# Weight ring of a top-2 MoE layer: eight slots of 2 MB dealt in halves become four slots of 4 MB dealt whole

## The chip, the cores and the metric

The kernel runs on one core of one Trainium2 chip. The metric is the device time of one execution in microseconds (us); lower is better. A core has five engines with instruction streams of their own: TensorE (PE, matmuls; its weight loads are listed as PEld), VectorE (DVE), ScalarE (ACT), GpSimd (POOL) and SyncE (SP), which here issues the loads. The loads run on 16 DMA engines from the chip's memory into SBUF, the on-chip store of 128 partitions.

## What is computed

256 tokens of width 2048 pass through one decoder layer: attention and a gated recurrence side by side, an output projection, and then a mixture of experts, in which each of 32 experts is a SwiGLU of width 512 and each token goes to two of them. All is float32. The part that the change touches is, for each expert:

```python
def expert_block(args):
    xb, e = args
    hb = jax.nn.silu(xb @ w1[e]) * (xb @ w3[e])     # w1, w3: 2048 x 512
    return hb @ w2[e]                               # w2: 512 x 2048
```

w1, w3 and w2 of one expert are 4 MB each (4.194 million bytes), so all experts are 384 such MB, or 402.7 million bytes.

## The kernel before

Each engine has one program, written out by hand, and semaphores between them. The first 680 us compute the layers ahead of the experts. Their weights pass through `wslot`, a tile of eight slots of 2 MB (16 KB in each partition), which afterwards holds the experts' weights.

**The experts.** They are taken in eight groups of four (`group(g)`, `q` counts the four). At a group's start PE gathers the group's tokens, 32 for each expert (`gather(0)` and `gather(1)`, L1269), from a one-hot matrix that DVE builds (`onehots`, L1765 and L1769). For each expert, PE multiplies the 32 tokens with w1 and w3 side by side (L1325): the 512 columns are split over four column groups `c` of the array that run at once, and of the 16 rows that each partition holds, rows 0 to 7 come first (`half` 0) and then rows 8 to 15 (`half` 1). ACT and DVE form the gated product (L920, L1806, L1807), PE turns it (L1334), ACT copies it out (L922), and PE multiplies it with w2 (L1347). After four experts PE scatters the results back to the tokens (L1360), and DVE adds them to the residual (L1819). The group loop runs seven times; the last group is written out separately (`closing`), with the work on overflowing experts ahead of it (L1829 to L1837) and the tail behind it.

**The ring.** SP loads an expert in six pieces of 2 MB (`load_expert`, L567): w1 rows 0 to 7 of each partition, w3 rows 0 to 7, then the other half of w1 and of w3, then two halves of w2. A partition's share of w1 or w3 is a run of 16 KB in memory, since w1 is dealt as `(p k)`, 16 neighbouring rows to a partition. w2 is dealt as `(k p)`: a partition's share of a piece is two rows of 8 KB that lie apart. PE counts four quarters for each expert (`quarter_used`: after each half of w1 and w3, after each half of w2), and SP refills a slot as soon as its quarter is counted (`load_next`, L602). SP issues in program order, so a piece that waits holds up those behind it. Eight pieces are loaded ahead of the loop: two during the last projection (L592, L594), the rest when its units come free.

**The end.** The last expert's second half of w2 is split into two loads of 1 MB (L615), so that only a quarter of the w2 matmuls (L1374) is left when the last of them lands.

Of the kernel before, what the change touches and what calls it, by code (L numbers as in the profile page):

```python
# [34 lines left out]
P = 128  # L35
# [3 lines left out]
KD = D // P  # L39
# [25 lines left out]
SLOTS = 8  # L65
LOADS = 6
RING = (4, 6, 0, 1, 2, 3, 5, 7)
CAP = SL
# [76 lines left out]
def hybrid_block(nc, x, w_in, attn_sinks, hgrn_lb_logits, hgrn_norm_g, w_br_attn, w_br_hgrn, w_out,  # L145
# [3 lines left out]
    with ctx:  # L149
# [166 lines left out]
        id_in = sem("id_in")  # L316
        loaded = [sem(f"loaded{s}") for s in range(SLOTS)]
        o_hi_ready = sem("o_hi_ready")
# [84 lines left out]
        scattered = sem("scattered")  # L403
        quarter_used = sem("quarter_used")
        mask_ready = sem("mask_ready")
# [74 lines left out]
        def slot_of(n):  # L480

            return RING[n % SLOTS]

# [39 lines left out]
        def _(sp):  # L523
# [42 lines left out]

            def load_expert(e, s, at, ahead=0):  # L567

                if s < 4:
                    src = (w1_p, w3_p)[s % 2][ahead:NE][bass.ds(e, 1), :, (s // 2) * KS:(s // 2 + 1) * KS, :]  # L570
                    dst = slot(at)
                else:
                    src = w2_k[ahead:NE][bass.ds(e, 1), :, 2 * (s % 2):2 * (s % 2) + 2, :]
                    dst = slot_w2(at)
                sp.dma_start(dst, src.rearrange("a p k n -> (a p) k n")).then_inc(loaded[at], 16)  # L575

            def first_load(at):
                n = RING.index(at)
                load_expert(n // LOADS, n % LOADS, at)

            for n in range(NC * CU):
                c, part = divmod(n, CU)
                sp.wait_ge(unit_used, N_WO + n - UNITS + 1)
                sp.dma_start(w_raw[:, n % UNITS], wo_k[:, part * KU:(part + 1) * KU, c * CH:(c + 1) * CH])\
                    .then_inc(unit_in[n % UNITS], 16)
                if n in (CU - 1, CU):

                    b = n - CU + 1
                    sp.dma_start(resid[:, b, :], x[0, b * P:(b + 1) * P, :]).then_inc(x_in[b], 16)
                if n == 2 * CU - 2:  # L590
                    sp.wait_ge(ohT_done, HEADS + ONE)
                    first_load(4)  # L592
                if n == 3 * CU - 3:
                    first_load(6)  # L594
# [7 lines left out]
            def load_next(e, j):  # L602
# [7 lines left out]
            for j in range(GX * LOADS - SLOTS - 1):  # L610
                load_next(NE - GX, j)
            sp.wait_ge(quarter_used, (NE - GX) * 4 + 4 * 2 + 2)
            at = slot_of(GX * LOADS - 1)
            for k, there in ((2, loaded[at]), (3, last_in)):
                sp.dma_start(slot_w2(at)[:, k % 2, :], w2_k[NE - 1][:, k, :]).then_inc(there, 16)  # L615

# [3 lines left out]
            with sp.If(n_over > 0):  # L620
                with sp.Fori(0, n_over) as j:
                    e = sp.value_load(over_i[0:1, bass.ds(j, 1)], min_val=0, max_val=NE - 1)
                    for s in range(6):
                        if s == 0:
                            sp.wait_ge(oh13_ready, j * TB + ONE)
                        if s == 4:
                            sp.wait_ge(oy_ready, j * 2 * NC + ONE)
                        load_expert(e, s, s)
            for n, (b, c, width) in enumerate(out_parts):
# [49 lines left out]
        def _(act):  # L679
# [226 lines left out]
            def group(g, closing=False):  # L906
# [8 lines left out]
                for q in range(GX):  # L915
                    hp = pair[0][:, q % 2, :]
                    yp = pair[1][:, q % 2, :]
                    act.wait_ge(quarter_used, g * (4 * GX) + (4 * q + 2))
                    act.wait_ge(ghid_ready, g * GX + q + ONE)
                    nc.scalar.activation(geh, hp[:, 0:P], ACT.Tanh, scale=0.5).then_inc(ge_exp, 1)  # L920
# [4 lines left out]
                    act.wait_ge(quarter_used, g * (4 * GX) + (4 * q + 4))  # L925
# [43 lines left out]
        def _(pe):  # L969
# [288 lines left out]
            def wait_load(g, n):  # L1258

                pe.wait_ge(loaded[slot_of(n)], g * (16 * GX * LOADS // SLOTS) + 16 * (n // SLOTS + 1))  # L1260
            def group(g, closing=False):
# [44 lines left out]
                for q in range(GX):  # L1306
# [9 lines left out]
                    for half in range(2):  # L1316
                        for m in range(2):
                            wait_load(g, LOADS * q + 2 * half + m)
                        at, other = slot_of(LOADS * q + 2 * half), slot_of(LOADS * q + 2 * half + 1)
                        for k in range(KS):  # L1320
# [19 lines left out]
                    if closing and q == GX - 1:  # L1340
                        break
                    for k in range(4):
                        if k % 2 == 0:
                            wait_load(g, LOADS * q + 4 + k // 2)
                        at = slot_of(LOADS * q + 4 + k // 2)
                        for c in range(4):
                            last = nc.tensor.matmul(yp[c * SL:(c + 1) * SL, :], ghT[:, k * SL:(k + 1) * SL],  # L1347
                                                    slot_w2(at)[:, k % 2, c * CH:(c + 1) * CH],
                                                    start=(k == 0), stop=(k == 3))
                        if k % 2 == 1:  # L1350
                            last.then_inc(quarter_used, 1)

# [15 lines left out]
            for k in range(4):  # L1368
                if k % 2 == 0:
                    wait_load(GROUPS - 1, GX * LOADS - 2 + k // 2)  # L1370
                if k == 3:
                    pe.wait_ge(last_in, 16)
                for c in range(4):
                    last = nc.tensor.matmul(pair[1][c * SL:(c + 1) * SL, 1, :], ghT[:, k * SL:(k + 1) * SL],  # L1374
                                            slot_w2(slot_of(GX * LOADS - 2 + k // 2))[:, k % 2, c * CH:(c + 1) * CH],
                                            start=(k == 0), stop=(k == 3))
# [9 lines left out]
            with pe.If(n_over > 0):  # L1386
# [13 lines left out]
                with pe.Fori(0, n_over) as e:  # L1400
                    for b in range(TB):
                        pe.wait_ge(hid_ready, e * 2 + b + ONE)
                        for half in range(2):
                            for m in range(2):
                                s = 2 * half + m
                                if b == 0:
                                    pe.wait_ge(loaded[s], e * 16 + 16 * (1 + NE * LOADS // SLOTS))
                                for k in range(KS):
# [4 lines left out]
                    for b in range(TB):  # L1413
# [7 lines left out]
                        for half in range(2):  # L1421
                            if b == 0:
                                pe.wait_ge(loaded[4 + half], e * 16 + 16 * (1 + NE * LOADS // SLOTS))
                        for c in range(NC):
# [7 lines left out]
        def _(dve):  # L1432
# [352 lines left out]
            def group(g, closing=False):  # L1785
# [11 lines left out]
                for q in range(GX):  # L1797
# [7 lines left out]
                    dve.wait_ge(ghT_ready, g * GX + q + ONE)  # L1805
                    link(nc.vector.scalar_tensor_tensor(ghid, geh, 1.0, hp[:, 0:P], ALU.add, ALU.mult))  # L1806
                    nc.vector.tensor_tensor(ghid, ghid, hp[:, P:2 * P], ALU.mult).then_inc(ghid_ready, 1)  # L1807
                    if closing and q == GX - 1:
                        break
                    dve.wait_ge(quarter_used, g * (4 * GX) + (4 * q + 4))  # L1810
                    for c in (2, 3):
# [101 lines left out]
```

## Time and profile before

| | |
|---|---|
| median of three runs | 1621.62 us (1621.53 to 1622.24) |
| the profiled execution | 1620.0 us |
| its span, first to last instruction | 1618.2 us, so 1.8 us lie around it |
| mean granted TensorE clock | 0.911 of 2.4 GHz |
| PE / DVE / ACT busy | 1249.6 / 579.3 / 383.8 us |
| moved by DMA | 526.31 MB, 523.42 MB of it read |

An engine's busy time is the time in which at least one of its instructions ran. PE's share says little by itself, since matmuls are pipelined and PE also waits. Times inside the trace are counted from the first instruction.

### The profile page before, as it was taken

Reading aid. Unit: us, or ns where it says so; the run is one execution under the profiler, and the core shown is the slowest. Engines: PE = TensorE matmul, PEld = TensorE weight load, DVE = VectorE, ACT = ScalarE, POOL = GpSimd, SP = SyncE. Lnnn points to the kernel's source line nnn. Section 1 sums busy time; section 2 is a strip of 40 time slices with the busy share of each in tenths; the row PEclk is TensorE's granted clock in tenths of the full one; section 3 lists DMA queues with packets and bytes.
Section 4 is the critical chain, followed back from the end, with each engine's and each line's share of the span. In section 5 each row is a group of like instructions: output and inputs, shape, how many; then the busy total and the mean of one; then the engine's idle time right before and its main releaser. Section 6 shows DMA issues by size and latency. Waiting matters only on the chain.

```text
span 1618.2 us, 22720 instructions
## 1 busy us (share of the span) xinstructions
PE 1249.6 (77%) x9409; PEld 848.5 (52%) x9409; DVE 579.3 (36%) x992; ACT 383.8 (24%) x549; POOL 15.3 (1%) x49
## 2 busy tenths in 40 slices
PE   7999999999999999875755755855756665755854
PEld 6888888888888888742422422422422422422522
DVE  6766776767767654400200200201101102002012
ACT  6444344443434435310100100100100100100101
POOL 0000000000001000000000000000000000000000
PEclk9999999999999999987978987978987978888888
DMA  7655555555556586999999999999999999999996
GB/s 276 187 174 166 157 175 163 167 172 156 165 174 190 181 309 238 361 400 422 428 425 426 427 425 428 426 424 428 426 426 427 425 427 428 423 428 427 423 427 252
DMA packets 151222, 526.31 MB, mean 325 GB/s; under 512 B 11232, under 2 KB 77056, under 8 KB 117888
## 3 DMA queue, kind: packets, MB, share of 16 engines
q1 hardware_dynamic: 145968, 522.97, 81.9%
q10 hardware_dynamic: 5200, 2.57, 0.5%
q8 instruction: 40, 0.66, 0.2%
q14 instruction: 14, 0.11, 0.0%
HBM read 523.42 MB, written 2.10 MB: 325 GB/s over the span
## 4 chain that ended last, share of the span: by engine, by line
PE 54%; DMA 42%; DVE 2%; issue 1%; SPq 1%; ACT 0%; DVEq 0%; ACTq 0%
DMA wslot<-in_w 42%; PE pair L1011 12%; PE pair L1013 12%; PE pair L1012 12%; PE pair L1325 7%; PE four L1269 2%; PE pair L1347 2%; PE four L1360 1%; PE four L1109 1%; DMA wslot<-in_w_in 1%; SPq L575 0%; PE four L1079 0%; PE four L1113 0%; PE four L1097 0%; DVE resid L1889 0%
## 5 line engine op out<-in xcount | busy, mean ns | idle before, releaser
L1325 PE MATMUL pair<-wslot,gates 128*32 128x256 f32 x4096 | 319.6, 481 | 246.3 <-DMA wslot<-in_w 246.3
L1325 PEld LDWEIGHTS pair<-wslot,gates 128*32 128x32 f32 x4096 | 174.2, 137 | 396.1 <-issue 354.7
L1464 DVE TENSOR_TENSOR w_lo<-wslot,w_hi 128x2048 fp32r<-128x2048 f32 x107 | 244.1, 2288 | 48.4 <-ACT w_hi L701 47.6
L701 ACT ACTIVATE w_hi<-wslot 128x2048 fp32r<-128x2048 f32 x107 | 204.8, 1914 | 148.1 <-DMA wslot<-in_w_in 62.0
L1011 PE MATMUL pair<-w_hi,act_hi 128*128 128x512 f32 x576 | 229.1, 398 | 0.0
L1806 DVE SCALAR_TENSOR_TENSOR qa<-qa,pair 128x128 f32<-128x128 f32 x32 | 9.2, 288 | 611.8 <-ACT qa L920 611.8
L1013 PE MATMUL pair<-w_hi,act_lo 128*128 128x512 f32 x576 | 224.7, 390 | 0.0
L1012 PE MATMUL pair<-w_lo,act_hi 128*128 128x512 f32 x576 | 224.1, 389 | 0.0
L1347 PE MATMUL pair<-wslot,qa 128*32 128x512 f32 x992 | 119.6, 611 | 30.7 <-ACT qa L922 18.0
L920 ACT ACTIVATE qa<-pair 128x128 f32<-128x128 f32 x32 | 8.9, 278 | 516.5 <-PE pair L1325 516.5
L1011 PEld LDWEIGHTS pair<-w_hi,act_hi 128*128 128x128 f32 x576 | 108.2, 188 | 23.3 <-issue 2.7
L1013 PEld LDWEIGHTS pair<-w_hi,act_lo 128*128 128x128 f32 x576 | 108.1, 188 | 23.3
L1012 PEld LDWEIGHTS pair<-w_lo,act_hi 128*128 128x128 f32 x576 | 108.3, 188 | 21.2
L1812 DVE COPY gates<-pair 32x512 f32<-32x512 f32 x62 | 42.9, 691 | 165.1 <-PE pair L1347 164.1
L1347 PEld LDWEIGHTS pair<-wslot,qa 128*32 128x32 f32 x992 | 31.1, 111 | 96.9 <-issue 63.5
L1269 PE MATMUL four<-qa,gates 128*128 128x128 f32 x512 | 65.6, 290 | 16.1 <-DVE qa L1769 10.5
L1269 PEld LDWEIGHTS four<-qa,gates 128*128 128x128 f32 x512 | 62.7, 203 | 25.3 <-DVE resid L1819 14.9
L1011 PE MATMUL pair<-w_hi,o_hi 128*128 128x512 f32 x192 | 75.5, 393 | 0.0
L1012 PE MATMUL pair<-w_lo,o_hi 128*128 128x512 f32 x192 | 74.7, 389 | 0.0
L927 ACT ACTIVATE gates<-pair 32x512 f32<-32x512 f32 x62 | 36.4, 587 | 143.2 <-PE pair L1347 142.4
L1360 PE MATMUL four<-gates,qa 128*128 128x512 f32 x112 | 49.7, 597 | 11.4 <-DVE gates L1812 11.4
L909 ACT ACTIVATE gates<-four 128x512 f32<-128x512 f32 x32 | 19.1, 597 | 149.7 <-PE four L1269 149.7
(263 smaller groups left out, 1043.7 us busy)
## 6 DMA issues: line engine op xcount, KB each, us to landing
wslot<-in_w SPq DMA_DIRECT2D x191, 2048.0 KB, 32.2
wslot<-in_w_in SPq DMA_DIRECT2D x43, 1024.0 KB, 5.1
wslot<-in_w_in SPq DMA_DIRECT2D x128, 256.0 KB, 3.6
wslot<-in_w_out SPq DMA_DIRECT2D x16, 1024.0 KB, 5.0
wslot<-in_w_br_attn SPq DMA_DIRECT2D x8, 1024.0 KB, 5.0
wslot<-in_w_br_hgrn SPq DMA_DIRECT2D x8, 1024.0 KB, 5.0
resid<-in_x SPq DMA_DIRECT2D x4, 512.0 KB, 9.0
resid<-in_x SPq DMA_DIRECT2D x2, 1024.0 KB, 8.3
```

What stands on the lines that cost most here:

```text
L701: nc.scalar.activation(w_hi[u % UNITS][:, :, :], w_raw[:, u % UNITS], ACT.Copy).then_inc(hi_ready, 1)
L909: nc.scalar.activation(xg[:, 4 * j:4 * j + 4, :], four[:, j, :].rearrange("p (k n) -> p k n", n=P), ACT.Copy).then_inc(xg_copied, 1)
L927: nc.scalar.activation(yg[q * SL:(q + 1) * SL, c * CH:(c + 1) * CH], yp[c * SL:(c + 1) * SL, :], ACT.Copy).then_inc(yg_act, 1)
L1011: nc.tensor.matmul(dst[:, b, :], xh, wh, start=(k == first), stop=False)
L1012: nc.tensor.matmul(dst[:, b, :], xh, wl, start=False, stop=False)
L1013: last = nc.tensor.matmul(dst[:, b, :], xl, wh, start=False, stop=(k == end - 1))
L1269: last = nc.tensor.matmul(flat4[:, k * P:(k + 1) * P], hn_k[:, b, k * P:(k + 1) * P], ghs[:, b, :], start=(b == 0), stop=(b == TB - 1))
L1325: last = nc.tensor.matmul(hp[c * SL:(c + 1) * SL, 0:2 * P], xg[:, kk, q * SL:(q + 1) * SL], wslot[:, at:other + 1:other - at, k * CH + c * ...
L1347: last = nc.tensor.matmul(yp[c * SL:(c + 1) * SL, :], ghT[:, k * SL:(k + 1) * SL], slot_w2(at)[:, k % 2, c * CH:(c + 1) * CH], start=(k == ...
L1360: nc.tensor.matmul(four[:, c, :], swT[:, b * P:(b + 1) * P], yg[:, c * CH:(c + 1) * CH], start=True, stop=True).then_inc(back_ready, 1)
L1464: nc.vector.tensor_tensor(w_lo[u % UNITS][:, :, :], w_raw[:, u % UNITS], w_hi[u % UNITS][:, :, :].bitcast(F32), ALU.subtract)\
L1812: nc.vector.tensor_copy(yg[q * SL:(q + 1) * SL, c * CH:(c + 1) * CH], yp[c * SL:(c + 1) * SL, :])\
```

## The change

`wslot` is now used as four slots of 4 MB (`big`), 32 KB in each partition. A load brings a whole w1, w3 or w2 of an expert, in the order w1, w3, w2. `BIG_RING` says which slot the n-th load uses; load n reuses the slot of load n-4. PE counts three parts for each expert (`part_used`): after each half of w1 and w3, and after all of w2. SP refills w1's and w3's slots when both halves are counted, and w2's when w2 is.

w2 is dealt as `(p k)`, four neighbouring rows to a partition, so a partition's share is one run of 32 KB. The hidden units of a partition are then 4p to 4p+3, and to fit them the column group `c` of the w1 and w3 matmuls reads every fourth column, c, c+4, c+8 and so on, in place of a stretch of 128.

The eight loads ahead of the loop, the four that follow them (w3 and w2 of expert 1) and the loads of the last expert are still made in pieces of 2 MB or 1 MB (`load_half`, and the lines behind the loop).

```diff
+BIGS = SLOTS // 2
+LOADS = 3
+BIG_RING = (2, 3, 0, 1)
+PARTS = 3
...
+        w2_p = w2[0].rearrange("e (p k) n -> e p k n", p=P)
+        big = wslot[:, :, :].rearrange("p (s h) n -> p s (h n)", h=2)
...
+            def load_rows(e, part, b, k, n, there, ahead=0):
+                rows = (w1_p, w3_p, w2_p)[part]
+                dst = big[:, b, :].rearrange("p (k n) -> p k n", k=(KD, KD, 4)[part])[:, k:k + n, :]
+                sp.dma_start(dst, rows[ahead:NE][bass.ds(e, 1), :, k:k + n, :].rearrange("a p k n -> (a p) k n")).then_inc(there, 16)
...
+            def load_half(n, h):
+                e, part = divmod(n, LOADS)
+                half = (KS, KS, 2)[part]
+                load_rows(e, part, big_of(n), h * half, half, rest_in[n] if h else loaded[big_of(n)])
...
             for u in range(UNITS):
                 sp.wait_ge(unit_used, N_ALL - UNITS + 1 + u)
-                first_load(u)
-            for at in (5, 7):
-                first_load(at)
...
-                sp.wait_ge(quarter_used, e * 4 + (4 * (j // LOADS) + (1, 1, 2, 2, 3, 4)[j % LOADS]))
-                n = j + SLOTS
-                load_expert(e, n % LOADS, slot_of(n), ahead=n // LOADS)
+                load_half(2 + u // 2, u % 2)
+            for n in (0, 1):
+                load_half(n, 1)
+            for h in range(2):
+                sp.wait_ge(part_used, h + 1)
+                for n in (4, 5):
+                    load_half(n, h)
+
+            def load_next(e, m):
+                done, part = divmod(m + 2, LOADS)
+                sp.wait_ge(part_used, e * PARTS + (done * PARTS + (2, 2, 3)[part]))
+                b = big_of(6 + m)
+                load_rows(e, m % LOADS, b, 0, (KD, KD, 4)[m % LOADS], loaded[b], ahead=2 + m // LOADS)
             with sp.Fori(0, NE - 2 * GX + 1, GX) as e:
-                for j in range(GX * LOADS):
-                    load_next(e, j)
...
+                for m in range(GX * LOADS):
+                    load_next(e, m)
+            for m in range(LOADS):
+                load_next(NE - GX, m)
+            gate, up, down = (big_of(GX * LOADS - LOADS + n) for n in range(LOADS))
+            sp.wait_ge(part_used, (NE - 2) * PARTS)
+            load_rows(NE - 1, 0, gate, 0, KS, loaded[gate])
+            sp.wait_ge(part_used, (NE - 2) * PARTS + 2)
+            load_rows(NE - 1, 1, up, 0, KS, loaded[up])
+            load_rows(NE - 1, 0, gate, KS, KS, rest_in[0])
+            load_rows(NE - 1, 1, up, KS, KS, rest_in[1])
+            load_rows(NE - 1, 2, down, 0, 2, loaded[down])
+            for k, there in ((2, rest_in[2]), (3, last_in)):
+                load_rows(NE - 1, 2, down, k, 1, there)
...
                                 last = nc.tensor.matmul(
                                     hp[c * SL:(c + 1) * SL, 0:2 * P], xg[:, kk, q * SL:(q + 1) * SL],
-                                    wslot[:, at:other + 1:other - at, k * CH + c * P:k * CH + (c + 1) * P],
+                                    big[:, at:other + 1:other - at, kk * CH + c:(kk + 1) * CH:4],
                                     start=(kk == 0), stop=(kk == KD - 1))
-                        last.then_inc(quarter_used, 1)
+                        last.then_inc(part_used, 1)
```

On SP, the loop's body before, for one expert's space (each load 128 partitions by the elements of a partition's share; `quarter_used` is PE's count):

```order
L575 ISA [waits quarter_used]
L575 DMA wslot<-in_w 128x4096
L575 DMA wslot<-in_w 128x4096 [waits quarter_used]
L604 REGISTER_ALU
L575 ISA [waits quarter_used]
L575 DMA wslot<-in_w 128x2x2048
L575 ISA [waits quarter_used]
L575 DMA wslot<-in_w 128x2x2048
L604 REGISTER_ALU
L575 ISA [waits quarter_used]
L575 DMA wslot<-in_w 128x4096
```

and the same place in the changed kernel, where three loads fill the space of one expert, with the loads behind the loop:

```order
L583 ISA [waits part_used]
L583 DMA wslot<-in_w 128x8192
L618 REGISTER_ALU
L583 DMA wslot<-in_w 128x8192 [waits part_used] x2
...
L583 DMA wslot<-in_w 128x8192 [waits part_used] x3
L583 DMA wslot<-in_w 128x4096 [waits part_used] x2
L583 DMA wslot<-in_w 128x4096 x3
L583 DMA wslot<-in_w 128x2048 x2
```

Pieces of 128x4096 and 128x2x2048 have become 128x8192, and the waits ahead of them are fewer and later. On PE, the third expert of a group before (`loaded0` to `loaded7` are the slots' semaphores):

```order
L1325 MATMUL pair<-wslot,gates 32x256 [waits loaded3,loaded2,ghT_copied]
L1325 MATMUL pair<-wslot,gates 32x256 x31
L1325 MATMUL pair<-wslot,gates 32x256 [waits loaded7,loaded5]
L1325 MATMUL pair<-wslot,gates 32x256 x31
L1334 MATMUL pair<-cst,qa 128x128 [waits ghid_ready]
```

and in the changed kernel (`loaded0` to `loaded3` are the four slots):

```order
L1360 MATMUL pair<-wslot,gates 32x256 [waits loaded1,loaded0,ghT_copied]
L1360 MATMUL pair<-wslot,gates 32x256 x63
L1369 MATMUL pair<-cst,qa 128x128 [waits ghid_ready]
```

The wait in the middle is gone, and the first matmul now waits for all of w1 and w3. (The trace records each of these float32 matmuls as two, so a half of 32 is 64 in its rows.)

## Rows read from the trace of the kernel before

**Rows 1.** The page: span; DMA busy share and GB/s in 40 slices.

```profile
span 1618.2 us, 22720 instructions
...
DMA  7655555555556586999999999999999999999996
GB/s 276 187 174 166 157 175 163 167 172 156 165 174 190 181 309 238 361 400 422 428 425 426 427 425 428 426 424 428 426 426 427 425 427 428 423 428 427 423 427 252
```

**Rows 2.** The page: the chain that ended last, by engine.

```profile
PE 54%; DMA 42%; DVE 2%; issue 1%; SPq 1%; ACT 0%; DVEq 0%; ACTq 0%
```

**Rows 3.** Windows: stretch, its length, engines' busy time, granted clock, DMA share, GB/s.

```profile
687.20:690.10 2.90, 2.90 (x41) 2.15 (x34) 0.00 (x0) 0.00 (x0) 0.00 (x0) 1.00 0.33 73
847.58:857.50 9.92, 5.65 (x65) 2.92 (x65) 0.58 (x2) 0.56 (x2) 0.00 (x0) 0.83 1.00 416
857.50:877.08 19.58, 9.53 (x96) 3.76 (x96) 1.38 (x2) 1.17 (x2) 0.00 (x0) 0.83 1.01 430
...
965.60:975.54 9.94, 5.51 (x81) 2.96 (x81) 0.57 (x2) 0.56 (x2) 0.00 (x0) 1.00 1.01 420
...
700.00:1590.00 890.00, 553.51 (x5526) 282.81 (x5522) 112.23 (x232) 71.97 (x158) 0.00 (x0) 0.85 1.01 426
```

**Rows 4.** Timeline of PE at the first expert.

```profile
685.00 3.66 PE L1325 MATMUL pair<-wslot,gates 128*32 128x256 f32 x64
```

**Rows 5.** Timeline of PE through two experts of a group: start, length, idle before.

```profile
820.72 6.42 PE L1325 MATMUL pair<-wslot,gates 128*32 128x256 f32 x64 [3.59 <-DMA wslot<-in_w]
...
829.05 3.64 PE L1347 MATMUL pair<-wslot,qa 128*32 128x512 f32 x32 [0.55 <-ACT qa L922]
840.43 5.11 PE L1325 MATMUL pair<-wslot,gates 128*32 128x256 f32 x64 [7.74 <-DMA wslot<-in_w]
850.25 5.32 PE L1325 MATMUL pair<-wslot,gates 128*32 128x256 f32 x64 [4.71 <-DMA wslot<-in_w]
```

**Rows 6.** Chain from the end of one group to the first expert of the next.

```profile
889.62 1.97 PE pair L1347 x16
...
901.93 3.83 PE four L1269 x32
...
913.35 3.63 PE pair L1325 x64
```

**Rows 7.** The same chain into the closing group.

```profile
1480.22 1.97 PE pair L1347 x16
...
1496.52 6.52 PE four L1269 x32
...
1510.83 3.63 PE pair L1325 x64
```

**Rows 8.** Timeline of PE, two neighbouring matmuls of the projections.

```profile
580.00 0.39 PE L1011 MATMUL pair<-w_hi,o_hi 128*128 128x512 f32 x1
580.23 0.39 PE L1012 MATMUL pair<-w_lo,o_hi 128*128 128x512 f32 x1
```

**Rows 9.** DVE reading SBUF in steps: by line, and one line's min/median/max in ns.

```profile
L1612 DVE TENSOR_REDUCE norm_g<-norm_g 128x128 f32<-128x896 f32 x8 | 14.3, 1785 | 0.3
L1594 DVE TENSOR_TENSOR wslot<-wslot 128x128 f32<-128x128 f32 x8 | 2.3, 290 | 0.0
L1594 DVE TENSOR_TENSOR wslot<-wslot 128x64 f32<-128x64 f32 x8 | 1.8, 219 | 0.0
...
L1591 DVE COPY wslot<-wslot x56: 284/295/325, 114.9 to 477.7; 128x256 f32<-128x256 f32 x56
```

**Rows 10.** Timeline of PE at the end.

```profile
1589.72 5.35 PE L1325 MATMUL pair<-wslot,gates 128*32 128x256 f32 x64 [3.70 <-DMA wslot<-in_w]
...
1596.80 3.76 PE L1374 MATMUL pair<-wslot,qa 128*32 128x512 f32 x32 [0.37 <-ACT qa L922]
```

More of the change, by code:

```diff
@@ L316, in hybrid_block @@
         id_in = sem("id_in")
-        loaded = [sem(f"loaded{s}") for s in range(SLOTS)]
+        loaded = [sem(f"loaded{s}") for s in range(BIGS)]
+        rest_in = [sem(f"rest_in{n}") for n in range(2 * LOADS)]
         o_hi_ready = sem("o_hi_ready")
@@ L403, in hybrid_block @@
         scattered = sem("scattered")
-        quarter_used = sem("quarter_used")
+        part_used = sem("part_used")
         mask_ready = sem("mask_ready")
@@ L607, in _ @@
-            with sp.Fori(0, NE - 2 * GX + 1, GX) as e:
-                for j in range(GX * LOADS):
-                    load_next(e, j)
[L610 to L615, printed above, removed]
+                load_half(2 + u // 2, u % 2)
@@ new lines, in _, with load_expert @@
+            load_rows(NE - 1, 0, gate, KS, KS, rest_in[0])
[3 more added lines that the diff above has]
+                load_rows(NE - 1, 2, down, k, 1, there)
+            def load_expert(e, s):
+                if s < 4:
+                    src = (w1_p, w3_p)[s % 2][bass.ds(e, 1), :, (s // 2) * KS:(s // 2 + 1) * KS, :]
+                    dst = slot(s)
+                else:
+                    src = w2_k[bass.ds(e, 1), :, 2 * (s % 2):2 * (s % 2) + 2, :]
+                    dst = slot_w2(s)
+                sp.dma_start(dst, src.rearrange("a p k n -> (a p) k n")).then_inc(rest_in[s], 16)
@@ L917, in group @@
                     yp = pair[1][:, q % 2, :]
-                    act.wait_ge(quarter_used, g * (4 * GX) + (4 * q + 2))
+                    act.wait_ge(part_used, g * (PARTS * GX) + (PARTS * q + 2))
                     act.wait_ge(ghid_ready, g * GX + q + ONE)
-                    nc.scalar.activation(geh, hp[:, 0:P], ACT.Tanh, scale=0.5).then_inc(ge_exp, 1)
+                    nc.scalar.activation(geh, hp[:, gate_at(q):gate_at(q) + P], ACT.Tanh, scale=0.5).then_inc(ge_exp, 1)
                     act.wait_ge(ghT_ready, g * GX + (q + 1) + ONE)
@@ L1316, in group @@
                     for half in range(2):
-                        for m in range(2):
-                            wait_load(g, LOADS * q + 2 * half + m)
-                        at, other = slot_of(LOADS * q + 2 * half), slot_of(LOADS * q + 2 * half + 1)
+                        for n in (LOADS * q, LOADS * q + 1):
+                            if half == 0:
+                                wait_load(g, n)
+                            elif q < 2:
+                                pe.wait_ge(rest_in[n], 16)
+                            elif closing and q == GX - 1:
+                                pe.wait_ge(rest_in[n % LOADS], 32)
+                        at, other = sorted((big_of(LOADS * q), big_of(LOADS * q + 1)))
                         for k in range(KS):
@@ L1341, in group @@
                         break
+                    at = big_of(LOADS * q + 2)
                     for k in range(4):
-                        if k % 2 == 0:
-                            wait_load(g, LOADS * q + 4 + k // 2)
-                        at = slot_of(LOADS * q + 4 + k // 2)
+                        if k == 0:
+                            wait_load(g, LOADS * q + 2)
+                        if k == 2 and q < 2:
+                            pe.wait_ge(rest_in[LOADS * q + 2], 16)
                         for c in range(4):
                             last = nc.tensor.matmul(yp[c * SL:(c + 1) * SL, :], ghT[:, k * SL:(k + 1) * SL],
-                                                    slot_w2(at)[:, k % 2, c * CH:(c + 1) * CH],
+                                                    big_w2(at)[:, k, c * CH:(c + 1) * CH],
                                                     start=(k == 0), stop=(k == 3))
-                        if k % 2 == 1:
-                            last.then_inc(quarter_used, 1)
+                    last.then_inc(part_used, 1)
                 if not closing:
@@ L1368, in _ @@
             for k in range(4):
-                if k % 2 == 0:
-                    wait_load(GROUPS - 1, GX * LOADS - 2 + k // 2)
+                if k == 0:
+                    wait_load(GROUPS - 1, GX * LOADS - 1)
+                if k == 2:
+                    pe.wait_ge(rest_in[2], 32)
                 if k == 3:
@@ L1422, in _ @@
                             if b == 0:
-                                pe.wait_ge(loaded[4 + half], e * 16 + 16 * (1 + NE * LOADS // SLOTS))
+                                pe.wait_ge(rest_in[4 + half], e * 16 + 32)
                         for c in range(NC):
```

42 lines of the change are left out of this document (16 added, 26 removed).

## The prediction

> **What bounds the kernel now.** I read the page first. From slice 19 on, the DMA engines are busy all the time and move 422 to 428 GB/s [rows 1]; before that PE is the busy one. The chain that ended last is 54% PE and 42% DMA [rows 2]: PE up to the experts, then the weights' arrival. Second, the windows: from 700 to 1590 us the DMA share is 1.01 at 426 GB/s and PE is busy 553 of 890 us [rows 3], so there is no gap to close; what shortens this stage is a cheaper byte, and what lengthens it is any moment without a load under way. The last moment without one is 687.20 to 690.10, share 0.33 [rows 3], at its start: the eight first loads are in, and the next waits for PE's first half, which ends at 685.00 + 3.66 = 688.66 [rows 4]. Packets flow again at 690.1, so from a releasing matmul to the new load's packets it takes 1.5 us. From there the end is that moment, plus the bytes left over the rate, plus the tail.
>
> **Run length.** I cut windows where the loads change from w1 and w3 to w2: w2's 4 MB take 9.92 and 9.94 us in two places, w1 and w3 together 19.58, or 9.79 for each 4 MB [rows 3]. (The GB/s of such short windows are shifted by packets that straddle an edge; the lengths are not.) The two kinds differ in the run: 8 KB and 16 KB. Halving the number of runs saved 0.14 us for 4 MB, so a run costs a fixed bit beside its bytes, and halving once more should save 0.07: 9.72 us at 32 KB. An expert takes 9.93 + 19.58 = 29.51 us now and 3 x 9.72 = 29.16 then, 0.35 less. The loop and the three loads behind it bring 29 experts whole (2 to 30): 29 x 0.35 = 10.2 us. Expert 1's w2 and half of the last one's go from 8 KB to 16 KB runs: 0.14 + 0.07. Together **-10.4 us**. No run of 32 KB is in the trace. Bounds: runs of 32 KB cost what 16 KB ones do (9.79), 29 x 0.14 + 0.2 = -4.3; the fixed cost goes altogether (9.65), 29 x 0.56 = -16; no gain, 0. I take the value on the line through the two measured points.
>
> **The first loads.** Eight pieces of the same size as before, in another order: expert 0's second halves come last instead of third and fourth. They are hidden, since all eight have landed when the queue runs dry at 687.2 and PE's second half comes only after the gather behind 688.66 [rows 3, 4]. The restart hangs on the same PE half as before: **0**. Behind it two pieces are issued after each of PE's halves, as before, and expert 2's w1 after w2 of expert 0, so the queue holds 10 to 20 us of work throughout.
>
> **The coarser ring.** w1's and w3's slots come free together, after both halves. What hides this is the queue: when w3 of an expert lands (call it t), its w2 and the next w1 are still to come, 19.44 us of transfers. The first packet of the load behind comes about 2.7 us before PE sees a landing (w2's packets begin at 847.58, PE is released at 850.25 [rows 3, 5]), and a new load needs 1.5 us. So PE must have used both matrices by t + 19.44 - 2.7 - 1.5 = **t + 15.2**, or the DMA engines stand still. Three places:
>
> Inside a group PE has been waiting, and a first half after a wait takes 5.11 to 6.42 us [rows 5]; the second, with no wait ahead of it, takes 3.66 [rows 4]: t + 8.8 to 10.1. Slack 5 us.
>
> At a group's end w2 follows 1.9 us after the halves (827.14 to 829.05) and takes 3.64 [rows 5], so it ends at t + 14.3 to 15.6. From there to the end of the next group's first pair of halves, through scatter, gather and both halves, it is 891.59 to 916.98, 25.4 us [rows 6]. The next w3 lands at t + 29.16, so its slot comes free 10.5 to 11.9 us after its landing. Slack 3.3 to 4.7 us, six times.
>
> Into the closing group the same way takes 1482.19 to 1514.46, 32.3 us, since the overflow list and a gather of 6.52 us in place of 3.83 lie in it [rows 7]. The slot comes free 17.4 to 18.8 us after its landing: 2.2 to 3.6 us late, once. SP's next two loads, w3 and w2 of expert 29, stand behind that wait, and every later byte moves with them. Before, half of that space was released one half and a gather earlier. I take **+2.8 us**; below it 0, if the 16 engines run dry one after another and the lag is shorter, above it 4.
>
> The last expert's pieces: its w1 half waits for w2 of expert 29, the w3 half for both halves of expert 30. At that wait the queue holds 9.72 + 4.9 us, so PE has until t + 10.4 and needs 8.8 to 10.1: **0**, or 0.5 in a bad case.
>
> The waits of ACT and DVE on PE's count stand at the same matmuls as before, and SP issues half the loads, each well inside a load's 9.7 us: **0**.
>
> **Reading at a step of four.** The 64 matmuls of a half must not take longer for it. Their count, shape and concurrency stay. 64 take 3.66 us, 16 rounds of four column groups [rows 4], so each group's stream reads a column in 3660 / 16 / 256 = 0.89 ns. The projections' matmuls read 512 columns in 0.23 us, 0.45 ns each [rows 8]: PE reads a single stream twice as fast as these float32 streams need it. A stream that needs two accesses where it had one still fits. On DVE, which reads the same memory, the sum L1612 takes its 896 elements at a step of 128 and needs 1.99 ns for each, while L1594 at a step of two needs (290 - 219) / 64 = 1.11 ns; but the copy L1591, whose seven shapes go from runs of one element to runs of 64, lies between 284 and 325 ns for all of them [rows 9]. No row shows a matmul's moving operand at a step. I take **0**. Above: if PE's streams got an element only each 1.99 ns, as L1612 does, a half would take 2.2 times as long; if the four groups had to take turns, 4 times.
>
> One rule speaks against the change. The Trainium skill, Advanced Engine Details and Errata, section SBUF Cachelines, says that full rate needs at least two accesses in a row on the same 16-byte line, and that a new line at each access is penalised. A step of four float32 is just one column for each line. [...]
>
> **The end.** The last pieces come in the same order and sizes, and the last 1 MB still leaves a quarter of w2's matmuls. The last halves start at 1589.72 on a landing and w2's matmuls run from 1596.80 to 1600.56 [rows 10]; both hang on landings at the same distance from the last one: **0**.
>
> **Sum.** -10.4 + 2.8 = -7.6 us. The profiled execution, 1618.2 + 1.8 = 1620.0, becomes 1612.4; the median of the runs is 1.6 above it, 1621.6, and becomes **1614.0**.
>
> **Rivals.**
> *A step of four slows PE (slower than before).* Place: L1325's rows. From group end to next release there are four halves, so a factor s adds 14.6 (s - 1) us there; the slack of 4 us is gone at s = 1.27, and from s = 1.31 the stalls (six boundaries and the closing one) eat the 10.4 us. At s = 1.5: 6 x 3.3 + 10.1 - 10.4 = +20, 1641. At s = 2.2 the boundaries cost 6 x 13.5 + 20, and each expert inside a group about 3 us more: some 1780. With turns (s = 4) PE itself is the bound, near 1930. For it: L1612. Against it: L1591 and the reserve in rows 8. By the rule of SBUF Cachelines (the Trainium skill, Advanced Engine Details and Errata) it holds in some size.
> *Runs of 32 KB bring less.* If they move at the 16 KB rate: 1621.6 - 4.3 + 2.8 = 1620; if nothing is saved, 1624. For it: nothing longer than 16 KB was measured. Against it: the fixed bit is seen, and nothing suggests a floor, since 16 KB runs still gained.
> *The closing wait is hidden.* Then 1611.
>
> **How the numbers follow.** A measurement of this kernel tells 0.2%, 3.2 us, from no change. Main case (32 KB on the line, step free or nearly so, closing wait 0 to 4): 0.62, within 1608 to 1618. Less from the runs, or longer waits: 0.14, 1618 to 1625, a quarter of it still faster by over 0.2%, the rest no change. The step costs: 0.24, of which a quarter ends below 1634. The range 1608 to 1634 holds 0.62 + 0.14 + 0.06. Faster: 0.62 + 0.04 = 0.66; same 0.10; slower 0.24.
>
> **What the profile after would show.** Right: 87 loads of 4 MB, 431 or 432 GB/s over most of the stage, halves of 64 at 3.6 us when PE is warm, one short dip of the DMA share some 20 us into the closing group, and none at the other boundaries. Wrong: halves over 4.7 us in a warm stretch with DMA dips at every group (the step), 428 GB/s (the runs), or dips without slower halves (the ring).

## The result, and the profile after

The changed kernel takes **1686.95 us** (median of four runs, 1685.46 to 1687.74) against 1621.57 for the kernel before (1619.55 to 1622.24): a ratio of 1.0402 [1.0389, 1.0416]. The forecast was 1614.0 and 1608 to 1634. It is 4% slower, and the rival "A step of four slows PE" is the case that came.

The page of the changed kernel: its span, GB/s in 40 slices, the chain that ended last by engine, and the line of the w1 and w3 matmuls (busy us, mean ns of one, idle before).

```profile
span 1685.4 us, 22415 instructions
...
GB/s 260 186 175 164 166 171 160 165 175 155 171 175 183 228 321 272 332 425 425 351 432 429 358 430 431 358 431 431 359 430 430 356 431 432 355 429 434 288 387 201
...
PE 77%; DMA 19%; DVE 2%; issue 1%; ACT 1%; SPq 0%; DVEq 0%; ACTq 0%
...
L1360 PE MATMUL pair<-wslot,gates 128*32 128x256 f32 x4096 | 473.0, 633 | 172.3 <-DMA wslot<-in_w 172.3
...
wslot<-in_w SPq DMA_DIRECT2D x87, 4096.0 KB, 23.5
```

Read the GB/s row first. Before, it was level at 422 to 428 [rows 1]. Now there are two kinds of slices: 425 to 434, most of them above anything before, and in every third one a dip to some 355. The 87 loads of 4 MB do what they were to do between the dips. The chain has turned from DMA to PE (54% to 77%) [rows 2].

Windows of the changed kernel (stretch, its length, busy time of PE, PEld, DVE, ACT and POOL, granted clock, DMA share, GB/s): the restart, the dips, and two long stretches.

```profile
689.10:696.90 7.80, 7.80 (x71) 3.47 (x64) 0.00 (x0) 0.00 (x0) 0.00 (x0) 1.00 0.13 29
...
817.10:824.80 7.70, 6.58 (x57) 1.87 (x49) 0.57 (x2) 0.28 (x1) 0.00 (x0) 1.00 0.21 55
...
1562.10:1575.50 13.40, 12.37 (x109) 6.45 (x101) 0.57 (x2) 2.02 (x5) 0.00 (x0) 1.00 0.12 33
1629.30:1633.50 4.20, 3.00 (x25) 0.87 (x17) 0.57 (x2) 0.42 (x2) 0.00 (x0) 1.00 0.30 74
700.00:1590.00 890.00, 653.40 (x5217) 262.79 (x5213) 107.39 (x224) 68.98 (x152) 0.00 (x0) 0.91 0.94 402
830.00:940.00 110.00, 78.42 (x629) 33.39 (x629) 13.24 (x27) 7.33 (x16) 0.00 (x0) 0.89 1.00 433
```

Between two dips the DMA engines are full at 433 GB/s (before 426, [rows 3]). In a dip they stand nearly still, and PE works right through it at the full granted clock. There are six like the second row (7.2 to 7.7 us), one where each of the second to seventh groups begins, one of 13.4 us at the closing group and one of 4.2 us at the last expert's pieces. The timeline of PE says what it works on (start, length, idle before and what ended it).

```profile
687.85 7.43 PE L1360 MATMUL pair<-wslot,gates 128*32 128x256 f32 x64
...
770.16 14.71 PE L1360 MATMUL pair<-wslot,gates 128*32 128x256 f32 x128 [9.17 <-DMA wslot<-in_w]
...
804.57 7.44 PE L1360 MATMUL pair<-wslot,gates 128*32 128x256 f32 x64
...
815.92 7.43 PE L1360 MATMUL pair<-wslot,gates 128*32 128x256 f32 x64
...
835.90 14.87 PE L1360 MATMUL pair<-wslot,gates 128*32 128x256 f32 x128 [6.79 <-DMA wslot<-in_w]
...
1456.08 14.75 PE L1360 MATMUL pair<-wslot,gates 128*32 128x256 f32 x128 [6.62 <-DMA wslot<-in_w]
...
1586.63 14.82 PE L1360 MATMUL pair<-wslot,gates 128*32 128x256 f32 x128 [3.40 <-DMA wslot<-in_w]
...
1617.18 14.78 PE L1360 MATMUL pair<-wslot,gates 128*32 128x256 f32 x128 [10.33 <-DMA wslot<-in_w]
```

A half takes 7.43 us where it took 3.66 [rows 4]: 2.03 times as long. The first one does so while the DMA engines stand nearly still (share 0.13 in the first window), so it is not landing weights that slow it. Now follow one boundary. PE sees a w3 land at 770.16; the next w3 follows three loads later, at t = 770.16 + 29.16 = 799.3 (t, as in the prediction, is the landing from which a slot's release is counted). Behind the two gathers and two halves its slot comes free at 815.92 + 7.43 = 823.35, which is t + 24.0. The DMA engines ran out at 817.1 and move again at 824.8, 1.45 us behind that release. Inside a group the pair of halves ends at t + 14.9 (835.90 row), within the t + 15.2 of the prediction, and there is no dip.

The chain of the changed kernel at its end (start, length, what):

```profile
1647.79 14.64 PE pair L1360 x128
...
1678.45 3.70 DVE resid L1927 x4
```

Before, the last halves waited for a landing [rows 10]. Here both run on without one: PE is late, not the weights.

### The profile page after: what moved, and what is told of

Read it like the earlier page. It is cut to its first block, busy times and chain, and to the rows that moved or that the text cites. A ratio compares the mean times of both kernels' runs of the same rounds, so it can differ in the third digit from the quotient of the medians.

```text
span 1685.4 us, 22415 instructions
## 1 busy us (share of the span) xinstructions
PE 1403.1 (83%) x9409; PEld 844.7 (50%) x9409; DVE 579.4 (34%) x992; ACT 383.8 (23%) x549; POOL 15.3 (1%) x49
## 4 chain that ended last, share of the span: by engine, by line
PE 77%; DMA 19%; DVE 2%; issue 1%; ACT 1%; SPq 0%; DVEq 0%; ACTq 0%
PE pair L1360 28%; DMA wslot<-in_w 18%; PE pair L1041 12%; PE pair L1043 12%; PE pair L1042 12%; PE four L1299 4%; PE four L1396 3%; PE pair L1384 2%; PE four L1139 1%; DMA wslot<-in_w_in 1%; DVE gates L1850 0%; PE four L1109 0%; PE four L1143 0%; PE four L1127 0%; DVE resid L1927 0%
## 5 line engine op out<-in xcount | busy, mean ns | idle before, releaser
L1360 PE MATMUL pair<-wslot,gates 128*32 128x256 f32 x4096 | 473.0, 633 | 172.3 <-DMA wslot<-in_w 172.3
L1360 PEld LDWEIGHTS pair<-wslot,gates 128*32 128x32 f32 x4096 | 165.3, 131 | 465.5 <-issue 422.3
L1299 PEld LDWEIGHTS four<-qa,gates 128*128 128x128 f32 x512 | 63.2, 205 | 29.2 <-DVE resid L1857 14.9
L1384 PEld LDWEIGHTS pair<-wslot,qa 128*32 128x32 f32 x992 | 34.6, 112 | 79.1 <-issue 77.4
L1396 PE MATMUL four<-gates,qa 128*128 128x512 f32 x112 | 49.7, 597 | 11.4 <-DVE gates L1850 11.4
```

The lines of the kernel that those rows point to most:

```text
L1299: last = nc.tensor.matmul(flat4[:, k * P:(k + 1) * P], hn_k[:, b, k * P:(k + 1) * P], ghs[:, b, :], start=(b == 0), stop=(b == TB - 1))
L1360: last = nc.tensor.matmul(hp[c * SL:(c + 1) * SL, 0:2 * P], xg[:, kk, q * SL:(q + 1) * SL], big[:, at:other + 1:other - at, kk * CH + c:(k ...
L1396: nc.tensor.matmul(four[:, c, :], swT[:, b * P:(b + 1) * P], yg[:, c * CH:(c + 1) * CH], start=True, stop=True).then_inc(back_ready, 1)
```

## The experiments

Three theories stood. **The step:** reading at a step of four doubles a half, and the ring turns that into stalls. **The ring:** four whole slots stall by themselves. **The runs:** runs of 32 KB or what goes with them lose the time.

**1. The step undone alone.** The columns are again a stretch of 128; ring and runs stay. (The hidden units then don't match w2's rows.)

```diff
-big[:, at:other + 1:other - at, kk * CH + c:(kk + 1) * CH:4],
+big[:, at:other + 1:other - at, kk * CH + c * P:kk * CH + (c + 1) * P],
```

> The changed kernel with one thing undone: the column groups read stretches of 128 columns again, w2 stays dealt by four neighbouring rows. (The hidden units of a partition then do not match the rows of w2, so this run only tells the time.) Theory 1, the step: the doubled halves (64 matmuls in 7.44 us in place of 3.66) come from the step alone, and the ring stalls because its slots come free late. Then halves are back at 3.66 us, the six dips of the DMA share at group ends are gone, one dip of 2 to 4 us remains in the closing group, and the time is 1614 us (1611 to 1617), as predicted for the change without its step. Theory 2, the ring: releasing both halves together is enough to stall it. Then the dips of 7 us stay and the time is above 1660. Theory 3, the runs: writes of 32 KB into one partition slow PE's reads of it. Then halves stay at 7.4 us and the time near 1687.

Measured: 1612.69 us (1611.06 to 1614.29), ratio to before 0.995 [0.9933, 0.9966]. Page of this kernel (GB/s):

```profile
GB/s 267 192 172 176 158 159 182 157 164 176 157 174 175 188 293 261 342 390 431 432 431 434 432 431 431 433 433 430 433 433 432 430 432 433 431 430 434 415 419 261
```

Timeline of PE in this kernel, the same places as above:

```profile
686.33 3.66 PE L1360 MATMUL pair<-wslot,gates 128*32 128x256 f32 x64
...
762.19 9.58 PE L1360 MATMUL pair<-wslot,gates 128*32 128x256 f32 x128 [14.70 <-DMA wslot<-in_w]
...
799.05 3.66 PE L1360 MATMUL pair<-wslot,gates 128*32 128x256 f32 x64
...
820.39 9.50 PE L1360 MATMUL pair<-wslot,gates 128*32 128x256 f32 x128 [11.92 <-DMA wslot<-in_w]
...
1403.32 9.87 PE L1360 MATMUL pair<-wslot,gates 128*32 128x256 f32 x128 [9.86 <-DMA wslot<-in_w]
...
1461.72 9.68 PE L1360 MATMUL pair<-wslot,gates 128*32 128x256 f32 x128 [14.60 <-DMA wslot<-in_w]
...
1520.49 8.80 PE L1360 MATMUL pair<-wslot,gates 128*32 128x256 f32 x128 [3.55 <-DMA wslot<-in_w]
...
1550.97 9.44 PE L1360 MATMUL pair<-wslot,gates 128*32 128x256 f32 x128 [14.08 <-DMA wslot<-in_w]
```

No dip at any of the six boundaries: the slot that came free at t + 24.0 comes free at 802.71, t + 11.4 (t = 762.19 + 29.16). That one slice of an index is worth 74.3 us (1686.95 - 1612.69), and the theories of the ring and of the runs fall. The rows also say where the time went. They are the same instructions in both kernels, so their distance grows by what is lost between them:

| stretch | changed | step undone | lost |
|---|---|---|---|
| first half starts | 687.85 | 686.33 | 1.5 |
| to the landing at 770.16 / 762.19 | 82.31 | 75.86 | 6.5 |
| to 835.90 / 820.39, one boundary | 65.74 | 58.20 | 7.5 |
| to 1456.08 / 1403.32, five boundaries | 620.18 | 582.93 | 5 x 7.45 |
| to 1586.63 / 1520.49, closing | 130.55 | 117.17 | 13.4 |
| to 1617.18 / 1550.97 | 30.55 | 30.48 | 0.1 |
| to the last instruction, 1682.15 / 1606.04 | 64.97 | 55.07 | 9.9 |

(The last instruction is 1602.33 + 3.71 here.) The sum is 76.1. The 1.5 of the first row lies ahead of the experts; without it 74.6, against 74.3 by the medians.

**2. w2's runs put back as well.** As in 1, and w2 dealt as before, a load of 4 MB with four runs of 8 KB for each partition.

```diff
-rows = (w1_p, w3_p, w2_p)[part]
+rows = (w1_p, w3_p, w2_k)[part]
```

> The changed kernel with stretches of 128 columns and w2 dealt as before (four runs of 8 KB to a partition in a load of 4 MB); w1 and w3 keep their runs of 32 KB. Theory 1 (step): halves 3.66 us, 29 x 3 x 0.07 = 6 us slower than the kernel with all runs at 32 KB, that is 1620 us (1617 to 1623). Theory 2 (ring): above 1665. Theory 3 (runs): halves between 3.7 and 7.4 us, depending on whether w1 and w3 or w2 are landing.

Measured: 1617.77 us (1616.44 to 1618.71), ratio 0.9976 [0.9966, 0.9986], 5.1 above experiment 1. Timeline of PE in this kernel, the second and the seventh group at the same place:

```profile
820.10 8.70 PE L1360 MATMUL pair<-wslot,gates 128*32 128x256 f32 x128 [12.33 <-DMA wslot<-in_w]
...
1407.57 8.51 PE L1360 MATMUL pair<-wslot,gates 128*32 128x256 f32 x128 [12.33 <-DMA wslot<-in_w]
```

There are 60 loads between them, so 587.47 / 60 = 9.79 us each; in experiment 1 it is (1403.32 - 820.39) / 60 = 9.72. The long runs are a gain, of about the size forecast (6).

**3. The step alone, in the ring before.** Eight slots of 2 MB and quarters counted as before; the step of four, and w2 as `(p k)`, now two runs of 16 KB to a matrix.

```diff
-wslot[:, at:other + 1:other - at, k * CH + c * P:k * CH + (c + 1) * P],
+wslot[:, at:other + 1:other - at, k * CH + c:(k + 1) * CH:4],
```

> The kernel before with its eight slots of 2 MB, but with the step of four columns and w2 dealt by four neighbouring rows (16 KB runs). Theory 1 (step): halves take 7.4 us here too. But a slot's refill is due only after six pieces, 29.4 us less 4.2 of lag, from the landing, and even over a group's end PE is done some 20 us after it, so no dips; the time is 1621.6 - 62 x 0.07 for w2's longer runs + 3.8 at the first half + 2 at the last = 1623 us (1619 to 1628). Theory 2 (ring): no dips either, halves 7.4, the same time. Theory 3 (runs): halves 3.66 us, time 1617. If the step costs by itself wherever it stands: above 1660.

Measured: 1623.75 us (1623.1 to 1626.78), ratio 1.0016 [1.0007, 1.0026]. Windows of this kernel (columns as above), then its timeline of PE:

```profile
686.90:694.30 7.40, 7.40 (x69) 3.16 (x62) 0.00 (x0) 0.00 (x0) 0.00 (x0) 1.00 0.10 24
700.00:1590.00 890.00, 701.30 (x5567) 276.95 (x5563) 112.74 (x234) 72.45 (x160) 0.00 (x0) 0.93 1.01 428
```

```profile
845.51 7.46 PE L1326 MATMUL pair<-wslot,gates 128*32 128x256 f32 x64 [6.39 <-DMA wslot<-in_w]
...
1432.81 7.46 PE L1326 MATMUL pair<-wslot,gates 128*32 128x256 f32 x64 [6.36 <-DMA wslot<-in_w]
```

The halves are just as slow, 7.46 us, and PE is busy 701 of 890 us instead of 553 [rows 3]; yet the DMA share is 1.01 throughout. The finer ring refills half of the space one half and one gather earlier (at the second group 801.80 in place of 813.16), and no dip is left at the boundaries. What the 16 KB runs bring ((1432.81 - 845.51) / 60 = 9.79 us for 4 MB against 29.51 / 3 = 9.84, [rows 3]) is 29 x 0.14 = 4.1 us, and it is given back at the restart, whose gap goes from 2.9 us [rows 3] to 7.4. The last expert's slow halves cost the other 2.0: from their start to the last instruction it is 34.63 us, 32.59 before. So neither part costs much alone: the ring with the runs gains 9, the step with w2's 16 KB runs loses 2, and all together lose 65.

**4. A step of two.** Columns c, c + 2, ... of one half of the hidden units, so two neighbours are in each 16 bytes; w2 as two blocks `(h p k)`, two runs of 16 KB to a partition. The rest as in the changed kernel.

```diff
-big[:, at:other + 1:other - at, kk * CH + c:(kk + 1) * CH:4],
+big[:, at:other + 1:other - at,
+    kk * CH + c // 2 * T + c % 2:kk * CH + (c // 2 + 1) * T:2],
...
+w2_h = w2[0].rearrange("e (h p k) n -> e p h k n", h=2, p=P)
```

> The changed kernel with a step of two columns in place of four (column groups 0 and 1 take the even and odd columns of the first 256, groups 2 and 3 of the others), w2 dealt to fit in two runs of 16 KB to a partition. If the price of the step comes from each column standing on a 16-byte line of its own, two columns to a line cost nothing: halves 3.66 us, and the time is 1621.6 - 29 x (2 x 0.07 + 0.14) + 2.8 = 1616 us (1613 to 1619). If it grows with the step: halves of 5.5 us, dips of 3 us at group ends and about 1645. If any step doubles the halves: 7.4 us and 1690.

> The kernel with the step of two once more, beside the next one on the same chip: 1612.7 us again (1611.5 to 1614), one dip of 1.7 us in the closing group.

Measured: 1612.71 us (1612.55 to 1614.06), ratio 0.9949 [0.9932, 0.9966], and once more 1614.2 (1614.0 to 1614.65), 0.9953 [0.9939, 0.9966]. Timeline of PE:

```profile
798.70 3.83 PE L1369 MATMUL pair<-wslot,gates 128*32 128x256 f32 x64
...
820.09 9.15 PE L1369 MATMUL pair<-wslot,gates 128*32 128x256 f32 x128 [11.80 <-DMA wslot<-in_w]
...
1404.44 8.75 PE L1369 MATMUL pair<-wslot,gates 128*32 128x256 f32 x128 [10.09 <-DMA wslot<-in_w]
...
1462.97 10.11 PE L1369 MATMUL pair<-wslot,gates 128*32 128x256 f32 x128 [14.11 <-DMA wslot<-in_w]
...
1553.02 9.52 PE L1369 MATMUL pair<-wslot,gates 128*32 128x256 f32 x128 [15.80 <-DMA wslot<-in_w]
```

A step of two is nearly free, 3.83 us against 3.66, where four doubles. So it isn't the step as such, and the price does not grow in proportion to it: the doubling sets in between a step of 8 bytes and one of 16, and no run has a step between the two. The first time lies just below the expected 1613 to 1619, the second just above its 1611.5 to 1614; the runs don't say why the two differ by 1.5. This version computes the whole layer and is 0.5% faster than the kernel before.

**5. How many streams pay.** The changed kernel, but the first expert of each group is multiplied by one column group alone, the second by two, the third by four that read different rows of w1 and w3, the last as it was. (Products are left out or taken from other rows.)

```diff
-for c in range(4):
+for c in range((1, 2, 4, 4)[q]):
+    row = (kk + 4 * c) % KD if q == 2 else kk
...
-big[:, at:other + 1:other - at, kk * CH + c:(kk + 1) * CH:4],
+big[:, at:other + 1:other - at, row * CH + c:(row + 1) * CH:4],
```

> Where the price of the step sits. The changed kernel, all reads at a step of four, but the first expert of each group of four runs one column group alone (three quarters of its w1 and w3 products are left out), the second two of them (half left out), the third all four with each group reading another row of the weights (so that the four streams are on different lines at any time; its products are wrong), the fourth as in the changed kernel. Read from the lengths of the 16 rounds of a half. If each stream pays for itself (one line at each column): a round takes 0.46 us for one, two and four groups alike, halves 7.4 us. If the four streams share an access and pay only together: 0.23 us for one group (3.7 us for a half) and 0.46 only for four. If they collide on the same line: the third expert falls back towards 3.7 us and the fourth stays at 7.4.

Measured: 1684.83 us (one run). Timeline of PE: one half of the first expert, then both halves of the second, the third and the fourth:

```profile
803.30 7.40 PE L1361 MATMUL pair<-wslot,gates 128*32 128x256 f32 x16
...
834.18 14.64 PE L1361 MATMUL pair<-wslot,gates 128*32 128x256 f32 x64 [5.08 <-DMA wslot<-in_w]
...
863.41 14.79 PE L1361 MATMUL pair<-wslot,gates 128*32 128x256 f32 x128 [7.36 <-DMA wslot<-in_w]
...
892.55 14.85 PE L1361 MATMUL pair<-wslot,gates 128*32 128x256 f32 x128 [8.72 <-DMA wslot<-in_w]
```

16, 32 and 64 matmuls for a half, in one and the same 7.4 us. The four groups don't take turns, and reading the same row or different ones makes no difference: each stream pays for itself, 7.40 / 16 / 256 = 1.81 ns for a column, against 3.66 / 16 / 256 = 0.89 for four streams in stretches.

**6. The closing wait taken away.** Experiment 4's kernel, with the two loads that wait for the closing group's first halves split in two, each part released by its half. (SP's loop is shifted by two loads to make room for them, and PE waits for both parts.)

```diff
+for h in range(2):
+    sp.wait_ge(part_used, (NE - GX) * PARTS + h + 1)
+    for n, half in ((4, KS), (5, 2)):
+        load_rows(NE - GX + 1, n % LOADS, big_of(n), h * half, half, ...)
```

> The step of two, and w3 and w2 of the closing group's second expert loaded in halves of 2 MB, each when PE has used that half of the slot, as at the start. If the dip in the closing group is the wait for both halves, it goes, and the time falls by its 1.7 us less 0.2 for the shorter runs: 1611 us. If something else makes the dip, it stays and the time is that of the kernel beside it.

Measured: 1612.57 us (1612.51 to 1614.28), ratio 0.9943 [0.9929, 0.9957], beside 1614.2 of experiment 4's kernel in the same comparison. Windows at the closing group, of experiment 4's kernel, then of this one, and this one's timeline of PE:

```profile
1505.00:1525.00 20.00, 15.15 (x148) 7.14 (x151) 1.95 (x4) 2.89 (x7) 0.00 (x0) 0.96 0.93 383
```

```profile
1505.00:1525.00 20.00, 18.52 (x200) 9.61 (x198) 1.95 (x4) 3.47 (x8) 0.00 (x0) 1.00 0.99 422
```

```profile
1465.44 8.86 PE L1375 MATMUL pair<-wslot,gates 128*32 128x256 f32 x128 [13.83 <-DMA wslot<-in_w]
...
1553.29 9.33 PE L1375 MATMUL pair<-wslot,gates 128*32 128x256 f32 x128 [13.50 <-DMA wslot<-in_w]
```

The dip is gone, so it was the wait that made it. The nine loads across it take 87.85 us, where experiment 4's took 1553.02 - 1462.97 = 90.05: 2.2 less in the trace, 1.6 by the medians. The expected 1611 was not reached, since the kernel beside it took 1614.2 and not 1612.7. The intervals of the two ratios overlap, and experiment 4's kernel differs by 1.5 between its own two measurements, so the gain in the whole time is not settled; that the stretch across the dip is shorter is.

**7. Slow halves, but not at the boundary.** The changed kernel, with the first expert of each group read in a stretch (its hidden units don't match w2's rows); the other three, 48 halves of 64, stay slow. This asks whether a slow half costs by itself or only by the slot it releases late.

```diff
-big[:, at:other + 1:other - at, kk * CH + c:(kk + 1) * CH:4],
+big[:, at:other + 1:other - at, kk * CH + c:(kk + 1) * CH:4] if q else
+big[:, at:other + 1:other - at, kk * CH + c * P:kk * CH + (c + 1) * P],
```

> Whether the slow halves cost by themselves or only where the ring has no slack. The changed kernel, in which the first expert of each group reads stretches of 128 columns (its hidden units then do not match the rows of w2, so this run only tells the time) and the other three keep the step of four: 48 of 64 halves stay at 7.4 us. If a late slot is what costs: at a group's end PE is 7.6 us earlier than in the changed kernel, so the six dips of some 7 us nearly go (0 to 1 us each); the closing group keeps 5 to 6 us, the last expert's pieces 3 and the tail 6; the restart at the first expert is early again. That is 1612.7 + 4 + 3 + 6 + 2 = 1628 us (1622 to 1634). If each slow half costs alike: three quarters of the way from 1612.7 to 1687, 1668 us.

Measured: 1642.01 us (1640.12 to 1643.05), ratio 1.0124 [1.0107, 1.0141]. Above both the 1628 and its range, well below 1668. Timeline of PE:

```profile
823.20 14.69 PE L1360 MATMUL pair<-wslot,gates 128*32 128x256 f32 x128 [8.27 <-DMA wslot<-in_w]
...
881.73 14.81 PE L1360 MATMUL pair<-wslot,gates 128*32 128x256 f32 x128 [8.74 <-DMA wslot<-in_w]
...
923.80 3.66 PE L1360 MATMUL pair<-wslot,gates 128*32 128x256 f32 x64
...
1417.26 14.76 PE L1360 MATMUL pair<-wslot,gates 128*32 128x256 f32 x128 [5.87 <-DMA wslot<-in_w]
...
1540.81 14.85 PE L1360 MATMUL pair<-wslot,gates 128*32 128x256 f32 x128 [3.53 <-DMA wslot<-in_w]
```

The release at a boundary is at 927.46, with t = 881.73 + 29.16 = 910.9: t + 16.6, 1.4 too late, since the last expert of the group ahead is still slow. Five groups take 594.06 us here and 582.93 in experiment 1: 2.2 lost for each boundary, where the expectation had counted 0 to 1. The closing stretch loses 123.55 - 117.17 = 6.4. From 1540.81 the last expert and the tail lose another 11.7 (the spans differ by 32.0). So where the slot is late it costs, and 1.4 us over the limit already cost 2.2; why more than 1.4, no run shows. That slow halves inside a group are free is seen in the changed kernel itself: from the second expert of the second group to the fourth it takes 29.23 + 29.15 us (835.90, 865.13, 894.28), and experiment 1 takes 29.25 + 29.14.

## Why the prediction was wrong, step by step

**Reading at a step of four: 0** is the step that failed. It measured 7.43 us for a half in place of 3.66. The argument was a reserve: the projections' matmuls read a column in 0.45 ns, these streams in 0.89, so a second access would fit in between [rows 8]. Those rows are of other matmuls, and they show how fast neighbouring columns come, not what a step costs. A float32 stream whose columns lie 16 bytes apart needs 1.81 ns for each, alone or beside three others (experiment 5). The nearest row was the one named as the upper bound, L1612 of DVE at a step of 128, with 1.99 ns for an element [rows 9]; L1591, which spoke against it, reads by turns from two places at its run of one, in steps of 8 bytes in each, and writes neighbours swapped; each 16 bytes still serve two elements, so it never showed the case. The rule that spoke against the change was right: the Trainium skill, Advanced Engine Details and Errata, section SBUF Cachelines, wants at least two accesses in a row on one 16-byte line for full rate. The trace agrees on both sides of it: step two 3.83 us, step four 7.43. The runs show the step in bytes; that lines of 16 bytes are what counts, they don't show. What the step cost is the 74.3 us of experiment 1: late restarts and late slots, and PE's own halves at the end.

**The coarser ring** was right in its mechanism and, within some 2 us, its limit. The slot comes free at t + 11.4 with fast halves (forecast 10.5 to 11.9), without a dip. With slow ones it is at t + 14.9 inside a group, just within t + 15.2, without a dip; at a boundary t + 24.0, 8.8 too late, with 7.5 us lost; in experiment 7 t + 16.6, 1.4 too late, with 2.2 lost. **The closing wait**, +2.8 with 0 and 4 as bounds, cost 1.8 in experiment 1 (1461.72 to 1550.97 is 89.25 us, nine loads of 9.716 are 87.44) and 2.4 in experiment 4; taking the wait away took the dip with it.

**Run length**, -10.4, held. A load of 4 MB, from the second to the seventh group, against the value that the line through the two runs of before gives:

| kernel | runs of w1 and w3 / w2 | forecast | measured |
|---|---|---|---|
| experiment 2 | 32 KB / 8 KB | (2 x 9.72 + 9.93) / 3 = 9.79 | 9.79 |
| experiment 3 | 16 KB / 16 KB | 9.79 | 9.79 |
| experiment 4 | 32 KB / 16 KB | (2 x 9.72 + 9.79) / 3 = 9.74 | 584.35 / 60 = 9.74 |
| experiment 1 | 32 KB / 32 KB | 9.72 | 9.72 |

So the sum without the failed step stands: 1614.0 forecast, 1612.69 measured in experiment 1; the closing wait, 1.0 cheaper, is most of the difference.

**The first loads: 0** and **The end: 0** were tied to PE's halves and fell with them. The restart does hang on the same half, which now ends at 695.28 instead of 688.66 [rows 4]: 6.5 us lost by the fourth expert. At the end "both hang on landings" failed: the last two halves are 14.67 us of PE's own, and with the dip at the last pieces 9.9 us are lost.

**The rival** "A step of four slows PE" named the place and the point (slack gone at 1.27), but at a factor of 2.2 it gave some 1780, and 2.03 gave 1687. It multiplied every half at its full factor. A half after a wait already took 5.11 to 6.42 us [rows 5] and went to 7.4 only, so from one landing to the next boundary's release (770.16 to 823.35, and 762.19 to 802.71 in experiment 1) PE lost 12.7 us and not 15. And it charged 3 us to each expert inside a group, where t + 14.9 still fits and nothing is lost; that is most of the difference, since its other terms come to 1621.6 + 81 + 20 - 10.4 = 1712. A chance of 0.24 was too low for a rival with a rule and the nearest row on its side.

## What to carry to other kernels

Price an operand's access by its innermost step in bytes, by the nearest row that has such a step, and don't set a reserve read from dense streams against it. A slower consumer costs nothing until it frees a slot later than the queue behind it can cover, so work out that limit at every boundary before trading fine slots for coarse ones; then 14.9 against a limit of 15.2 costs nothing, 16.6 some 2 us and 24.0 some 7.5 each time. Where a layout asks for a step, look for the half-way one: a step of two with runs of 16 KB gave 1612.71 and 1614.2 here, about as good as full stretches with 32 KB (1612.69).

## What the runs showed of the hardware

The step of four takes the same time at either granted clock, while a stretch does not. Windows within a pair of halves that follows a wait, its L1360 alone (PE and PEld busy, clock, DMA share, GB/s), of the changed kernel:

```profile
836.00:840.00 4.00, 4.00 (x36) 1.49 (x40) 0.50 1.06 459
842.00:846.00 4.00, 4.00 (x43) 1.22 (x39) 1.00 1.08 467
```

and of experiment 1:

```profile
820.40:824.40 4.00, 4.00 (x40) 1.93 (x44) 0.50 1.05 451
825.50:829.50 4.00, 4.00 (x81) 2.18 (x76) 1.00 1.01 434
```

The x counts the matmuls of which any part falls in the window. At a granted clock of 0.50 (1.2 GHz) the two kernels have about as many in four microseconds, 36 and 40. At 1.00 (2.4 GHz) the stretch has 81, the step of four only 43, and its pair takes 14.69 to 14.87 us after a wait, with some 4 us of it at 0.50, as 2 x 7.43 without one. For float32 a step of four costs about as much as half the clock, and at half the clock hardly anything more.

A queue refilled a little late loses time without a standstill. In experiment 7 a boundary loses 2.2 us on average; the window over the release still reads a DMA share of 0.93, at 369 GB/s. Against 433 that is 5.5 x (1 - 369 / 433) = 0.8 us; the rest lies behind it, where the next two stretches of 30 us (941.67 to 971.29 and to 1001.40) read 419 and 422 GB/s at a share of 0.99 and 1.00.

```profile
925.00:930.50 5.50, 3.72 (x61) 1.76 (x57) 0.57 (x2) 0.55 (x2) 0.00 (x0) 1.00 0.93 369
```
